# The seven staged products of a pass are added to their accumulators by one DMA of 2016 columns instead of two of 1152 and 864

### Which function is being tuned?

```python
def _conv_ffn(xn, s_ffn, p):
    u = xn @ p['ffn_w_in']                       # 2048 -> 2 x 5632
    u, buf = _causal_dwconv(u, s_ffn, p['ffn_conv_w'], p['ffn_conv_b'])
    a, b = jnp.split(u, 2, axis=-1)
    return (jax.nn.silu(a) * b) @ p['ffn_w_out'], buf.astype(xn.dtype)   # 5632 -> 2048
```

### Which lines change?

The two transfers of a staged pass become one of all 2016 columns (1008 KB), issued when product 6 is out, with one semaphore. ACT waits for it before product 0 of the next staged pass, and no longer before product 4. DVE's two waits become one. 30 transfers are issued in place of 60. The bytes are the same.

```diff
-                for half, (first, stop) in enumerate(((0, M_SPLIT), (M_SPLIT, 7))):
-                    pool.wait_ge(*product_out(p, stop - 1))
-                    pool.dma_start(m_of(j, first, stop), m_stage[:, first * HALF:stop * HALF], accum_op=ALU.add)\
-                        .then_inc(m_acc[half], 16)
+                pool.wait_ge(*product_out(p, 6))
+                pool.dma_start(m_of(j), m_stage[:], accum_op=ALU.add).then_inc(m_acc, 16)
...
-                        if before and q in (0, M_SPLIT):
-                            act.wait_ge(m_acc[q // M_SPLIT], 16 * before)
+                        if before and q == 0:
+                            act.wait_ge(m_acc, 16 * before)
...
             def take_pass(p):
-                for half in range(2):
-                    ve.wait_ge(m_acc[half], accumulated(p))
+                ve.wait_ge(m_acc, accumulated(p))
...
             def combine(j):
-                    for half in range(2):
-                        ve.wait_ge(m_acc[half], accumulated(p))
+                    ve.wait_ge(m_acc, accumulated(p))
```

More of the change, by code:

```diff
@@ L100 @@
 M_AT = (0, 2, 3, 1, 5, 6, 4)
-M_SPLIT = 4
 LAST_STD = (0, 1, 2, 3, 4, 5, 6, 7, 12, 13, 14, 15, 8, 9, 10, 11)
@@ L439, in build @@
         block_in.append(sem("block_in4"))
-        m_acc = [sem("m_acc0"), sem("m_acc1")]
+        m_acc = sem("m_acc")
         block = ctx.enter_context(nc.Block())
```

### What did one profiled run look like?

How to read it: one execution, slowest core, us unless ns; L and a number is a source line. 1 busy time by engine, 2 the same in 40 slices (tenths; PEclk the granted TensorE clock), 3 DMA queues, 4 the chain that set the end, 5 groups by cost and what they waited for, 6 DMA issues and landing times.

```text
span 2564.9 us, 48674 instructions
## 1 busy us (share of the span) xinstructions
PE 2462.2 (96%) x20078; PEld 2423.8 (94%) x20078; DVE 1837.9 (72%) x2763; ACT 1080.8 (42%) x1653; POOL 444.8 (17%) x268
## 2 busy tenths in 40 slices
PE   7999999999999999999999999999999899999986
PEld 7999999999999999899999999999998898989986
DVE  6543555755236368898888888988888767676778
ACT  5332222433213245444444444444445545545542
POOL 3333223433233361000000000000000011111115
PEclk9999999999999999999999999999999999999998
DMA  5223237622472424233333333333334367676883
GB/s 178 83 82 96 77 121 260 211 75 72 136 255 82 156 68 143 86 112 107 108 108 111 107 111 113 112 103 106 111 106 145 102 159 184 162 184 157 200 209 119
DMA packets 106284, 334.29 MB, mean 130 GB/s; under 512 B 11344, under 2 KB 16080, under 8 KB 105184
## 3 DMA queue, kind: packets, MB, share of 16 engines
q1 hardware_dynamic: 66400, 229.53, 28.1%
q10 hardware_dynamic: 31040, 70.90, 7.7%
q0 software_dynamic: 8640, 30.97, 6.7%
HBM read 255.77 MB, written 44.62 MB: 117 GB/s over the span
## 4 chain that ended last, share of the span: by engine, by line
PE 76%; DVE 11%; DMA 5%; ACT 4%; issue 3%; SPq 0%; POOL 0%; ACTq 0%; DVEq 0%
PE psum_proj L1379 18%; PE psum_proj L1381 9%; PE psum_proj L1880 7%; PE psum_proj L1882 7%; PE psum_proj L1881 7%; PE psum_work L1880 7%; PE psum_work L1882 7%; PE psum_work L1881 7%; DMA raw<-in_weights_dram 4%; PE psum_work L1379 1%; ACT ops_a L1205 1%; DVE w_lo L2534 1%; DVE w_lo L2527 1%; PE psum_work L1381 1%; DVE arena L2450 1%
## 5 line engine op out<-in xcount | busy, mean ns | idle before, releaser
L1379 PE MATMUL psum_proj<-x_hi,w_hi 128*128 128x288 f32 (+2 forms) x1696 | 510.9, 301 | 15.0 <-DVE x_lo L2031 12.9
L1379 PE MATMUL psum_proj<-x_lo,w_hi 128*128 128x288 f32 (+2 forms) x1696 | 501.2, 296 | 0.0
L1381 PE MATMUL psum_proj<-x_hi,w_lo 128*128 128x288 f32 (+2 forms) x1696 | 500.8, 295 | 0.0
L613 POOL TENSOR_TENSOR w_lo<-raw,w_hi 128x1024 fp32r<-128x1024 f32 x128 | 321.7, 2515 | 619.6 <-ACT w_hi L707 619.6
L707 ACT ACTIVATE w_hi<-raw 128x1024 fp32r<-128x1024 f32 x138 | 145.3, 1056 | 486.5 <-PE psum_proj L1381 412.0
L1379 PEld LDWEIGHTS psum_proj<-x_hi,w_hi 128*128 128x128 f32 x1696 | 320.7, 189 | 22.2 <-issue 15.4
L1379 PEld LDWEIGHTS psum_proj<-x_lo,w_hi 128*128 128x128 f32 x1696 | 320.0, 189 | 2.7 <-issue 1.9
L1381 PEld LDWEIGHTS psum_proj<-x_hi,w_lo 128*128 128x128 f32 x1696 | 319.7, 188 | 0.0
L668 POOL DMA_DIRECT2D arena<-m_stage x60 | 51.9, 868 | 1456.8 <-ACT m_stage L1225 1455.0
L1880 PE MATMUL psum_proj<-ops_a,w_hi 128*128 128x288 f32 x808 | 245.3, 304 | 29.9 <-issue 10.6
L1880 PE MATMUL psum_work<-ops_a,w_hi 128*128 128x288 f32 x782 | 234.8, 300 | 16.7 <-issue 13.0
(11 more groups left out here) (452 smaller groups left out, 6786.6 us busy)
## 6 DMA issues: line engine op xcount, KB each, us to landing
raw<-in_weights_dram SPq DMA_DIRECT2D x386, 512.0 KB, 3.6
arena<-m_stage POOLq DMA_DIRECT2D x30, 576.0 KB, 5.2
arena<-m_stage POOLq DMA_DIRECT2D x30, 432.0 KB, 7.2
g_spill<-x_flat ACTq DMA_DIRECT2D x44, 288.0 KB, 2.1
x_flat<-g_spill SPq DMA_DIRECT2D x18, 576.0 KB, 5.1
spill<-tail ACTq DMA_DIRECT2D x24, 288.0 KB, 2.1
arena<-in_xT_dram SPq DMA_DIRECT2D x4, 1152.0 KB, 10.6
y_spill<-arena ACTq DMA_DIRECT2D x4, 1152.0 KB, 4.9
```

The source lines that it names most:

```text
L613: nc.gpsimd.tensor_tensor(w_lo[:, slot], raw[:, r], w_hi[:, slot].bitcast(F32), ALU.subtract).then_inc(lo_ready, 1)
L1379: nc.tensor.matmul(banks[:, n, 0:b - a], w_hi[:, slot, k], (hi, lo)[part][:, a:b], start=first and part == 0, stop=False)
L1381: mm = nc.tensor.matmul(banks[:, n, 0:b - a], w_lo[:, slot, k], hi[:, a:b], start=False, stop=last)
```

### How long did it take before?

| | us |
|---|---|
| median of 3 runs (2564.46 to 2573.86) | 2566.02 |
| the profiled execution, its own time | 2566.72 |
| its span in the profile | 2564.9 |
| PE busy | 2462.2 (96%) |
| DVE busy | 1837.9 (72%) |
| ACT busy | 1080.8 (42%) |
| POOL busy | 444.8 (17%) |

### Faster or slower?

New time over old: 1.0045, so close to no change.

The changed kernel takes 2581.85 us (median of 6 runs, 2578.5 to 2584.12) against 2567.7 for the kernel before beside it. The ratio is 1.0045, 95% interval 1.0033 to 1.0058: 11.6 us slower, between 8.5 and 14.9. The forecast was 3 us. The sign and "within 0.5%" held, the size did not: the measured loss is about four times the sum, and beyond its upper bound of 8.3 us. The median itself lies 1.9 us above the range of 2562 to 2580; the kernel before had moved by 1.7 us between its first three runs and these six. By the ratio, 1.0045 times the 2566.02 us that the forecast started from is 2577.6, inside the range. That is owed to the room which the range gave to the spread and to the rival, not to the sum, whose upper bound ends at 2574.3.

A forecast was written before the change was run, and what follows sets the result against it. The prediction held PE, 96% busy, and its chain through weight loads to bound the kernel, not the number of transfers. Terms 0.3 + 0.2 + 0.8 + 2.2 less 0.5 gave +3.0 us, median 2569.0 us, range 2562 to 2580.

The forecast's parts named there:

- the sum: All priced terms of the stage: 0.3 + 0.2 + 0.8 + 2.2 = 3.5 us, less 0.5, giving +3.0 us.
- upper bound of 8.3 us: Upper ends of the terms added: 0.3 + 1.0 + 0.3 + 2.3 + 4.4 = +8.3 us.
- Issue and landing of the one transfer: Staged passes: issued at the second's time, landing 7.0 us later undisturbed, 8 to 9 us beside weight loads.
- The rival of slow long rows: Accumulating transfer: 8064-byte rows take twice the sum, landing 12.3 us after issue; some 40 us, 2606; chance 0.05.
- ACT's wait: Before product 0 of the next pass: one wait of 1.7 us near 2490, 0 taken for PE, 0.3 for combine(5).
- Combine: DVE's wait at 2437.90 for the transfer issued at 2430.91: landing 0.1 to 0.3 us later, on the chain, +0.2.
- Weight loads: Main term, loads sharing the DMA engines with the accumulation: +0.8 near 2441 and +2.2 for four chain loads.
- The four loads that were priced at +2.2 us: Chain loads at 2162.89, 2290.70, 2352.10 and 2485.88, coming after both parts: half of 1.1 us late each.
- The near tie at 2441: Weight load issued at 2441.70 goes ahead of the one transfer or waits for it: 0 to +2.3, taken +0.8.
- The 0.5 us taken off for loads that go ahead: Weight loads in the stage that now go ahead of the transfer: 0.5 us subtracted from the 3.5 us.
- PE-full stretches at zero: Loads from 2060 to 2127 us, where PE is full, cost nothing because matmuls of loaded units cover them.
- a weight load waits behind the whole block: Nine chain loads over 4.5 us each held by the second part's 2.2 us: 20 us, 2586; chance 0.09.

The follow-up runs named there:

- the one with passes 32 to 37: Against the kernel before: one transfer of 2016 columns in passes 32 to 37, two as before in passes 8 to 31; 1.0026, +6.7 us.
- the nine passes: Against the kernel before: one transfer in nine passes (9 to 11, 16 to 19, 24, 25) where PE is busy all the time, two elsewhere; 1.0004.
- both parts late: Against the kernel before: the two transfers and their two semaphores stay, but both are issued when product 6 is out; 1.0021, +5.4 us.

### Why the forecast had the sign and not the size

- *Issue and landing of the one transfer.* Right where undisturbed: issued at the second's time (2437.49, 0.3 us after the last copy), 7.1 us to land (issue at 2096.07), 5.3 us of the engines, proportional rows. The rival of slow long rows is out. Beside loads it was more than the 8 to 9 us forecast: three of the 30 took 10.2, 10.2 and 11.3 us, past the 9.7 us that the forecast had named as a sign of being wrong.
- *ACT's wait.* Right: one of 1.6 us in the kernel with only the wait moved (1.7 forecast), without an effect that can be seen. In the changed kernel it is 2.7 us near 2504, and a second one of 1.2 us near 2474 that the forecast did not have, because that transfer had been delayed by the loads beside it (9.4 us). The cover of 1.3 us rested on 8.4 us as the longest landing; the kernel before has one of 11.5 us (issue at 2466.18), which the forecast did not read.
- *Combine.* 0.2 us forecast for the first; measured waits 0.5 and 2.2 us, the larger at the third combine, again behind a disturbed landing.
- *Weight loads.* The term that was mis-sized: 3.0 us less 0.5 in the sum. Three things are in it. The four loads that were priced at +2.2 us came out right in sum, though not each: +0.6, +0.6, -0.5 and +1.7 us (the third went from 6.75 to 6.27). Other loads on the chain were put at nothing (the reason given: where other traffic has pulled the two parts apart, the last landing does not move), and eight of them grew as well, by 0.1 to 1.2 us, 4.0 us in all. With passes 8 to 31 changed alone the loss is 3.9 us (1.3 to 6.7). The near tie at 2441 was put at +0.8 us, between 0 and 2.3. It was 4.1 us in the changed kernel and 3.2 in the one with passes 32 to 37. Its upper end took the block as one piece that the load lets pass; in fact load and accumulation slow each other while they overlap: the one transfer took 8.7 us there instead of 7.0. About 2.2 of the 4.1 us is luck of the reading, since the same load took 7.9 to 8.0 us in half of the traces with two parts in that pass. The last six passes together are 6.7 us (4.4 to 9.0), where the sum had 0.3 + 0.2 + 0.8 and half a microsecond for the load near 2486. The 0.5 us taken off for loads that go ahead did not come in: the load issued at 2082.92 went ahead and took 4.4 us instead of 6.0, but the one behind it 7.1 instead of 5.1.
- *PE-full stretches at zero.* Consistent with the nine passes at 1.0004; the interval allows up to 3.6 us.
- *Rival "a weight load waits behind the whole block"*, at 20 us and 0.09. It had the place right (loads issued behind the block land behind it) and not the mechanism: the load takes turns with the block's rows, 80 packets each over 2451:2455. The Trainium skill ("DMA: Bandwidth & Descriptors", section "Queues, rings and completion order"), named there, has an engine finish a packet of one queue, here a transfer's whole share of an engine, before it turns to the next. The load that went between the two parts in the kernel before agrees with it; the 80 and 80 packets of the changed kernel do not, and the measurement decides.
- *What stays open.* How the loss divides is measured only as far as: both parts late +5.4 us, the one transfer 6.2 us more; and +3.9 us for the first 24 passes, +6.7 for the last six. The reason why six whole passes cost 6.7 us while pass 33 alone and passes 36 and 37 alone cost nothing measurable is argued from one trace each; passes 32, 34 and 35 were not tried alone.

### What carries over to other kernels?

A transfer that nobody waits for is not free while it shares the DMA engines with loads that somebody does wait for: leave it out once to see what it costs (here 11.9 us), and look at the landing times of the other loads, not at its own waits. Merging two such transfers saved only issues of an idle engine here; it started the first half later and gave the loads beside it longer rows to take turns with. Where collisions decide, look at all loads of the stage and at more than one trace: a price taken from a single near tie changes with 0.5 us of timing, by 2.2 us at the load of pass 33. Whether a sum over all loads would have forecast the 11.6 us was not tried.

### What was not expected of the hardware?

- Which of two transfers issued close together goes first flips within half a microsecond. In the traces of this case, 17 weight loads issued on SP's queue 0.05 to 0.38 us behind an accumulating transfer landed before it, and 8 issued 0.57 to 0.81 us behind landed after it (no load of g or h in flight, no second part issued yet). The first packet of an undisturbed accumulation moves 1.43 us after its issue, that of an undisturbed weight load 0.97 us after, in the kernels before and after; the difference of 0.46 us lies where it flips.
- A load that starts behind a transfer under way does not always wait for all of it: in the changed kernel and in the one with passes 32 to 37 its packets alternate with the 8064-byte rows (80 and 80, 107 and 112 packets).
- An accumulating transfer slows down beside loads: 6.8 us at best for 1008 KB, 7.1 at 2096.07, but 8.7 us in pass 33 and up to 11.5 with the load of h in flight. A weight load alone needs about 1.6 us of all engines (46.9% of 3.5 us at 2368.5 in the kernel before), which is what the 8.7 us are above 7.1.
